# A gated delta-rule scan with the triangular inverse doubled in four groups a pair, and a scaled identity at its entry

## What was changed

- The transposition group T is gone. The block of the inverse that it turned is computed in its transposed form by one more 32x32 product a matrix, beside Z0; VectorE writes it scaled into `T`, and ScalarE copies the diagonal blocks of `T` (`diagonal`) one chunk ahead. So there are four groups a pair, at other places; Z1 writes to another bank and one of its two copies goes to ScalarE (`spread_second`).
- The values are handed to VectorE by heads, four tiles each, and read at places 5 and 9 in place of 11 and 12.
- The state S is multiplied by its decay on ScalarE; VectorE adds the increment of both heads in one operation.
- In the second pass the logs beyond the diagonal are masked on GpSimd, by addition, in place of a maximum on VectorE.
- At the entry the last row tile's layer norm and square go in two halves, and the last two tiles are turned by a product with an identity scaled by the row's factor; ScalarE writes the scaled tiles for blocks 4 to 7 later.

The diff, cut to its core (declarations of semaphores and counts of waits elsewhere are left out):

```diff
@@ -1430,14 +1431,18 @@
                         nc.scalar.activation(w.hi[0][:], raw[0][:], ACT.Copy).then_inc(early_hi, 1)
-                    act.wait_ge(normed, t + 1)
-                    act.wait_ge(sum_ok, 2 * TT + t)
-                    nc.scalar.activation(junk[:], resid[:, t, :], ACT.Square, accum_out=row_f[:, t:t + 1])\
-                        .then_inc(sum_ok, 1)
+                    for n, cols in enumerate(PARTS_OF[t]):
+                        act.wait_ge(normed, t + n + 1)
+                        act.wait_ge(sum_ok, 2 * TT + t + n)
+                        nc.scalar.activation(junk[:, cols], resid[:, t, cols], ACT.Square, scale=D_MODEL ** -0.5,
+                                             accum_out=(row_f, att_f)[n][:, t:t + 1]).then_inc(sum_ok, 1)
                     if t < TT - 1:
...
                         act.wait_ge(factor_ok, ROW_FACTOR[t])
-                        nc.scalar.activation(tok[:, t, 0:D_MODEL], resid[:, t, :], ACT.Copy, scale=row_f[:, t:t + 1])
+                        if t == TT - 2:
+                            nc.scalar.activation(tok[:, t, 0:P], ident, ACT.Copy, scale=row_f[:, t:t + 1])
+                        else:
+                            nc.scalar.activation(tok[:, t, 0:D_MODEL], resid[:, t, :], ACT.Copy, scale=row_f[:, t:t + 1])
@@ -1483,8 +1488,20 @@
             def last_factor(t):
+                nonlocal steps
                 pool.wait_ge(sum_ok, 2 * TT + t + 1)
-                rsqrt(row_f[:, t:t + 1], row_f[:, t:t + 1], 1.0 / D_MODEL, EPS2)
+                pool.wait_ge(pool_step, steps)
+                row = row_f[:, t:t + 1]
+                nc.gpsimd.tensor_scalar(row, row, 1.0, EPS2, ALU.mult, ALU.add).then_inc(pool_step, 1)
+                steps += 1
+                pool.wait_ge(pool_step, steps)
+                if t == TT - 1:
+                    pool.wait_ge(sum_ok, 2 * TT + t + 2)
+                    nc.gpsimd.tensor_tensor(row, row, att_f[:, t:t + 1], ALU.add).then_inc(pool_step, 1)
+                    steps += 1
+                    pool.wait_ge(pool_step, steps)
+                nc.gpsimd.tensor_tensor(row, row, half_neg[:, 0:1], ALU.pow).then_inc(factor_ok, 1)
@@ -1640,8 +1657,9 @@
                     own.wait()
-                    nc.vector.scalar_tensor_tensor(out=resid[:, t, :], in0=resid[:, t, :], scalar=ln_f[:, t:t + 1],
-                                                   in1=row_b[:], op0=ALU.mult, op1=ALU.add).then_inc(normed, 1)
+                    for cols in PARTS_OF[t]:
+                        nc.vector.scalar_tensor_tensor(out=resid[:, t, cols], in0=resid[:, t, cols], scalar=ln_f[:, t:t + 1],
+                                                       in1=row_b[:, cols], op0=ALU.mult, op1=ALU.add).then_inc(normed, 1)
                 dve.wait_ge(early_hi, 1)
@@ -1879,7 +1896,7 @@
-            return psZ[:, grp, :] if j else ps[:, 6 + grp, :]
+            return psA[:, grp, :] if j else ps[:, 6 + grp, :]
@@ -1887,12 +1904,10 @@
         BLOCK_PAIRS = ((slice(0, 32), slice(32, 64)), (slice(64, 96), slice(96, P)))
-        PARTS = (("V", 0), ("Z", 0), ("T", 0), ("V", 1), ("Z", 1))
-        PRODUCTS_AT = {1: ("Z", 0), 5: ("T", 0), 9: ("V", 1), 13: ("Z", 1)}
-        COPIES_AT = {3: (("Z", 0, 0),), 4: (("Z", 0, 1),), 7: (("T", 0, 0),), 8: (("T", 0, 1),),
-                     14: (("Z", 1, 0), ("Z", 1, 1))}
+        PARTS = (("V", 0), ("Z", 0), ("V", 1), ("Z", 1))
+        PRODUCTS_AT = {1: ("Z", 0), 5: ("V", 1), 9: ("Z", 1)}
+        COPIES_AT = {1: ((0, 0), (0, 1)), 4: ((0, 2),), 12: ((1, 0),)}
         TURNS_AT = {3: (0, 1), 4: (2, 3), 7: (4, 5), 8: (6, 7)}
-        CLIPS_AT = [(0, 5), (0, 14), (2, 14)]
         EXPS_AT = [(1, 2), (2, 2), (3, 6)]
@@ -2037,8 +2052,13 @@
                     pe.wait_ge(h_ok, e - 3)
+                    pe.wait_ge(xn_ok, 3)
                 for t in tiles:
-                    tr = nc.tensor.transpose(ps[:, 4 + e % 4, t * P:(t + 1) * P], xn[:, t, e * P:(e + 1) * P], ident)
+                    out = ps[:, 4 + e % 4, t * P:(t + 1) * P]
+                    if t < TT - 2 or e >= 4:
+                        tr = nc.tensor.transpose(out, xn[:, t, e * P:(e + 1) * P], ident)
+                    else:
+                        tr = nc.tensor.matmul(out, resid[:, t, e * P:(e + 1) * P], xn[:, t, 0:P], start=True, stop=True)
                 return tr
@@ -2200,21 +2221,22 @@
                         if j:
-                            pe.wait_ge(v_out, at(i, 4, j - 1, 2 + grp + 1))
+                            pe.wait_ge(v_out, at(i, 4, j - 1, 4))
+                        if j > 1:
+                            pe.wait_ge(u_ok2, at(i, 3, j - 1, 3))
+                            pe.wait_ge(u_second, at(i, 1, j - 1, 1))
                     else:
-                        pe.wait_ge(t_out, at(i, 2, j, q - 2))
-                elif kind == "Z":
+                        pe.wait_ge(u_ok2, at(i, 3, j, 2))
+                        pe.wait_ge(t_out, at(i, 1, j, 1))
+                        pe.wait_ge(t_diag, at(i, 2, j, 2))
+                        pe.wait_ge(zeros, i + 2)
+                else:
                     pe.wait_ge(v_out, at(i, 4, j, q))
...
                     else:
-                        pe.wait_ge(u_ok2, at(i, 4, j, 2))
+                        pe.wait_ge(u_ok2, at(i, 3, j, 2))
                         pe.wait_ge(ux_ok, at(i, 4, j, 4))
-                        if j:
-                            pe.wait_ge(vr_ok, at(i, 2, j, grp + 1))
-                else:
-                    pe.wait_ge(u_ok2, at(i, 4, j, 2))
-                    pe.wait_ge(ux_ok, at(i, 4, j, 2))
                 for c in range(TT):
@@ -2228,13 +2250,13 @@
                                                   start=True, stop=True)
-                    elif kind == "Z":
+                    else:
                         for even, odd in BLOCK_PAIRS:
...
                                                   start=True, stop=True)
-                    else:
-                        mm = nc.tensor.transpose(out[UP, 0:64], U[j % 2][UP, m, 0:64], ident[UP, 0:64])
-                mm.then_inc({"V": v_made, "Z": z_made, "T": t_made}[kind], 1)
+                        even, odd = BLOCK_PAIRS[0]
+                        mm = nc.tensor.matmul(out[odd, 0:32], Uc[odd, 8 * j + m, :], V0[odd, m, :], start=True, stop=True)
+                mm.then_inc({"V": v_made, "Z": z_made}[kind], 1)
@@ -2243,7 +2265,7 @@
                     for h in range(2):
-                        pe.wait_ge(s_ok, at(i, 5, j, S_COUNT[c] + (h - 1 if c > 1 and j + 1 < HB else 0)))
+                        pe.wait_ge(s_ok, at(i, 3, j, c))
                         mm = nc.tensor.matmul(ks_of(j)[:, h, :], st[:, slot, 1, cols], S[:, h, :], start=True, stop=True)
@@ -2251,10 +2273,12 @@
                     pe.wait_ge(st_in[slot], i * 128 + 32 * (j // 2 + 3))
+                if c == 0:
+                    pe.wait_ge(u_ok2, at(i, 3, j, 3))
+                    pe.wait_ge(u_second, at(i, 1, j, 1))
                 fill(4 * c)
...
                     pe.wait_ge(vr_ok, at(i, 2, j, 2))
-                    pe.wait_ge(u_ok2, at(i, 4, j, 4))
                 if c or j or i:
@@ -2433,7 +2457,7 @@
                                     double(i, j + 1, *PRODUCTS_AT[n], grp)
-                            if n == 15 and j + 2 < HB:
+                            if n == 13 and j + 2 < HB:
                                 for grp in range(2):
@@ -2499,6 +2523,9 @@
             for e in range(KT):
+                if e == 4:
+                    for t in (TT - 2, TT - 1):
+                        nc.scalar.activation(xn[:, t, :], resid[:, t, :], ACT.Copy, scale=row_f[:, t:t + 1]).then_inc(xn_ok, 1)
                 if e == 5:
@@ -2649,6 +2690,12 @@
                                              scale=dsel[:, 0, 2 * j + h, c:c + 1]).then_inc(qt_ok, 1)
+                    if c < TT - 1:
+                        act.wait_ge(ks_made, at(i, 3, j, c))
+                        act.wait_ge(s_ok, at(i, 3, j, c))
+                        for h in range(2):
+                            nc.scalar.activation(S[:, h, :], S[:, h, :], ACT.Copy,
+                                                 scale=dsel[:, 2, 2 * j + h, c:c + 1]).then_inc(s_faded, 1)
                 fill(4 * c)
@@ -2703,9 +2750,11 @@
                     evacuate(i, 0, "V", 0, grp)
+                diagonal(i, 0)
                 expand(i, 0)
...
                     evacuate(i, 0, "V", 1, grp)
+                spread_second(i, 0)
                 for grp in range(2):
@@ -2719,10 +2768,14 @@
                                 expand(i, j + 1)
-                            if n == 9:
+                            if n == 1:
+                                diagonal(i, j + 1)
+                            if n == 6:
                                 for grp in range(2):
                                     evacuate(i, j + 1, "V", 1, grp)
-                            if n == 15 and j + 2 < HB:
+                            if n == 12:
```

(119 more changed lines are left out.)

5 lines of the change are left out of this document (1 added, 4 removed).

## The computation

```python
def gated_deltanet(h, w_in, conv_w, a_log, dt_bias, norm_w, w_out):
    ...
    kb = k * beta[..., None]
    a_mat = jnp.where(strict, jnp.einsum('bhncd,bhnsd->bhncs', kb, k) * decay, 0.0)
    eye = jnp.eye(cs, dtype=f32)
    l_mat = a_mat + eye
    t_mat = lax.linalg.triangular_solve(l_mat, jnp.broadcast_to(eye, l_mat.shape), left_side=True,
                                        lower=True, unit_diagonal=True)
    u = jnp.einsum('bhncs,bhnsd->bhncd', t_mat, v * beta[..., None])
    w = jnp.einsum('bhncs,bhnsd->bhncd', t_mat, kb * jnp.exp(gc)[..., None])
    qk = jnp.where(lower, jnp.einsum('bhncd,bhnsd->bhncs', q, k) * decay, 0.0)
    ...
    def step(state, inp):
        qd, qkc, uc, wc, kd, gl = inp
        v_new = uc - jnp.einsum('bhcd,bhde->bhce', wc, state)
        o = jnp.einsum('bhcd,bhde->bhce', qd, state) + jnp.einsum('bhcs,bhse->bhce', qkc, v_new)
        state = state * gl[..., None, None] + jnp.einsum('bhcd,bhce->bhde', kd, v_new)
        return state, o
    ...

def second_block(...):
        ...
        hdn = rms_norm_2(x, norm_g[i]) * (1.0 + scale[:, None, :]) + shift[:, None, :]
        ...
        x = x + gate[:, None, :] * y
    return rms_norm_2(x, final_g)
```

## Baseline

| what | value |
|---|---|
| median of 3 runs | 1032.76 us |
| the profiled execution's own time | 1038.04 us |
| its span | 1036.1 us |
| mean granted TensorE clock | 0.99 |
| TensorE busy | 1009.2 us (97%) |
| TensorE weight loads busy | 817.8 us (79%) |
| VectorE busy | 645.3 us (62%) |
| ScalarE busy | 432.6 us (42%) |
| GpSimd busy | 194.0 us (19%) |

### One profiled run, no edit

How to read it: one execution, slowest core, us unless ns; L and a number is a source line. 1 busy time by engine, 2 the same in 40 slices (tenths; PEclk the granted TensorE clock), 3 DMA queues, 4 the chain that set the end, 5 groups by cost and what they waited for, 6 DMA issues and landing times. The chain is left out here.

```text
span 1036.1 us, 14695 instructions
## 1 busy us (share of the span) xinstructions
PE 1009.2 (97%) x5678; PEld 817.8 (79%) x5678; DVE 645.3 (62%) x1075; ACT 432.6 (42%) x875; POOL 194.0 (19%) x166
## 2 busy tenths in 40 slices
PE   8999999999999999999999999999999898999997
PEld 5888888888776677788878888888888788878886
DVE  4254566622237778767836866686497778967726
ACT  4222323423258863342524343455423556135432
POOL 0011000000001253100100001201103456114692
PEclk9999999999999999999999999999999999989999
DMA  9267634232414262142414346544333223133402
GB/s 320 81 224 258 229 113 151 82 122 82 154 41 113 78 204 91 62 142 82 167 59 146 122 160 229 181 139 144 104 143 123 63 81 103 44 119 100 167 2 81
DMA packets 60820, 132.25 MB, mean 128 GB/s; under 512 B 6096, under 2 KB 6480, under 8 KB 60624
## 3 DMA queue, kind: packets, MB, share of 16 engines
q1 hardware_dynamic: 58304, 118.67, 34.0%
q0 software_dynamic: 2304, 12.58, 3.4%
q10 hardware_dynamic: 144, 0.07, 0.0%
HBM read 117.09 MB, written 14.22 MB: 127 GB/s over the span
## 5 line engine op out<-in xcount | busy, mean ns | idle before, releaser
L289 DVE TENSOR_TENSOR w_lo<-raw,w_hi 128x2048 fp32r<-128x2048 f32 x56 | 132.0, 2356 | 211.6 <-ACT w_hi L285 195.7
L285 ACT ACTIVATE w_hi<-raw 128x2048 fp32r<-128x2048 f32 x51 | 97.4, 1912 | 194.8 <-PE projections_ps L125 156.9
L123 PE MATMUL projections_ps<-projections_x_hi,w_hi 128*128 128x512 f32 x208 | 81.1, 390 | 0.4 <-ACTq L649 0.4
L125 PE MATMUL projections_ps<-projections_x_hi,w_lo 128*128 128x512 f32 x208 | 80.9, 389 | 0.0
L124 PE MATMUL projections_ps<-projections_x_lo,w_hi 128*128 128x512 f32 x208 | 80.9, 389 | 0.0
L123 PE MATMUL projections_ps<-w_hi,projections_x_hi 128*128 128x512 f32 x192 | 74.9, 390 | 0.0
L125 PE MATMUL projections_ps<-w_hi,projections_x_lo 128*128 128x512 f32 x192 | 74.7, 389 | 0.0
L124 PE MATMUL projections_ps<-w_lo,projections_x_hi 128*128 128x512 f32 x192 | 74.7, 389 | 0.0
L246 DVE SCALAR_TENSOR_TENSOR resid<-resid,mixer_cw 128x512 f32<-128x512 f32 x96 | 64.9, 746 | 0.0
L123 PE MATMUL projections_ps<-w_hi,output_m_hi 128*128 128x512 f32 x128 | 51.2, 400 | 1.8 <-DVE resid L1572 0.8
L750 POOL TENSOR_TENSOR tok<-tok,attention_recip 128x512 f32<-128x512 f32 x8 | 8.3, 1042 | 229.9 <-DVE attention_recip L839 229.9
(11 more groups left out here) (371 smaller groups left out, 2421.5 us busy)
## 6 DMA issues: line engine op xcount, KB each, us to landing
raw<-in_w_in SPq DMA_DIRECT2D x26, 1024.0 KB, 5.0
raw<-in_gdn_w_in SPq DMA_DIRECT2D x24, 1024.0 KB, 5.1
tok<-in_ada_w POOLq DMA_DIRECT2D x16, 768.0 KB, 6.3
raw<-in_w_out SPq DMA_DIRECT2D x8, 1024.0 KB, 5.0
qkv_kept<-mixer_ring SPq DMA_DIRECT2D x8, 1024.0 KB, 4.2
mixer_st<-qkv_kept SPq DMA_DIRECT2D x32, 256.0 KB, 2.9
raw<-in_gdn_w_out SPq DMA_DIRECT2D x7, 1024.0 KB, 5.6
resid<-in_att_bias SPq DMA_DIRECT2D x16, 256.0 KB, 2.7
```

The source lines that it names most:

```text
L123: nc.tensor.matmul(out, w_hi, x_hi, start=first, stop=False, skip_group_check=True)
L125: return nc.tensor.matmul(out, w_lo, x_hi, start=False, stop=last, skip_group_check=True)
L285: self.nc.scalar.activation(self.hi[s][:], self.raw[s][:], ACT.Copy).then_inc(self.hi_ready, 1)
L289: engine.tensor_tensor(self.lo[s][:], self.raw[s][:], self.hi[s][:], ALU.subtract)\
```

## Forecast, written ahead of the run

The prediction took the kernel as bound by TensorE, 97% busy. Scan 5.0 us less and entry 1.2 us more summed to 3.8 us less, 1029.0 us, with 1024.5 to 1034.0 us as the range.

## Timing with the edit

The kernel needs nearly the same time, 0.37% more.

The change made the kernel slower: 1037.04 us (median of 6 runs, 1035.75 to 1037.71) against 1032.97 us for the kernel before in the same runs, a ratio of 1.0037 with a 95% interval of 1.0025 to 1.0050. That is 4.1 us.

The account below looks back on a forecast made before the run.

Parts of the forecast that it names:

- strongest way to be slower: State's update waits for ScalarE, late behind diagonals and exponentials; these and entry stalls lower the granted clock: 1036 us; slower 0.14.
- 1.2 us more: Entry: first transpositions about 1.3 us forward, against 2 to 3 us of stall; net 1.2 us more.
- 2 to 3 us of stall: Entry: ScalarE scales two 1024-column tiles, about 1.06 us each, behind its fourth evacuation, before TensorE turns the fifth block.
- The gain of 1.3 us: Entry: last row's square in halves and a 128-wide scaled identity bring the first transposes about 1.3 us forward.
- 5.0 us were expected: Scan: total of its work, order, round-trip, copy and mask terms, 5.0 us less.
- 3.6 us less work on TensorE: Scan: 64 transposes removed, 5.1 us; 64 new 32x32 products at 23 ns added, 1.5 us; all on the path.
- a bubble of 0.3 us each: Scan: a 1.14 us group leaves each pair's last chunk, others move one chunk ahead; six pairs gain 1.8 us.
- One round trip less ahead of each pass: Ahead of each pass: one round trip from TensorE through VectorE goes, about 0.7 us twice, 1.4 us.
- The two copies ahead of the state's copy in chunk 0: Scan, chunk 0: two copies of about 0.42 us delay the state's copy; half hidden, six times 0.4, 2.4 us back.
- The mask taken off VectorE: Scan: a mask taken off VectorE between two updates gives about 0.6 us.
- moving the state's multiplication to ScalarE starts the next product no earlier: Scan: one 256-wide addition replaces two 128-wide operations (0.60 us in all); no gain, next product already began after first head.
- the stall at the exponentials stays: ScalarE's stall of 1.9 us at the exponentials stays, so nothing is gained there.

## Review

### Why the prediction was wrong

The prediction was 1029.0 us, 3.8 us less than before, with 1036 us as its strongest way to be slower. Measured: 1037.04 us, 4.1 us more.

**The main cause is the new entry.** With the entry put back and all else of the change kept, the kernel took 1031.27 us, 5.8 us less. The new entry has TensorE turn the last two row tiles by a product with a scaled identity, and has ScalarE write the scaled tiles afterwards, two operations of 2.19 us together, behind its fourth evacuation. TensorE needs them for the fifth block, before its first product with weights. It waited 3.5 us, and the clock granted to it was 0.57 of full speed over 510 to 516 us, where the kernel before has 1.00. With the copies removed (all blocks turned by the product) both went, and the time was 1032.26 us.

**The entry: the stall was foreseen, its price was not.** The prediction put the entry at 1.2 us more, from 2 to 3 us of stall less 1.3 us that the first transpositions would come earlier. The step that failed is this sum.
- The stall was 3.5 us, over the range; the kernel before had none at that place.
- The gain of 1.3 us is absent. From the start of the first block's last transpositions to the first one of the second block, 7.79 us passed before (495.30 to 503.09) and 7.79 us after (495.03 to 502.82). The rows' squares did end 0.3 us sooner by that measure (the last at 500.70 us), but GpSimd, which makes the factor from them, was held: its operation on 128 numbers, 0.19 us in its three other places, took 1.01 us beside a subtraction on VectorE, and an added operation took 0.21 us. Without the hold the factor would have come about 0.3 us sooner, an estimate from these rows (an addition of 0.21 us and a power of 0.55 us behind the last square), so most of the 1.3 us was not there to be had.
- The low clock was named only in the strongest way to be slower, and had no term in the sum. It cost 2.43 us in the 12 products of 512 columns after the wait, which took 5.27 us for 2.84 us.
- The price of the products with the identity had no term either. Beside transpositions, two tiles turned so make a block of 0.58 us where four transpositions take 0.35 us, both at full clock, so about 0.9 us for the four blocks, an estimate.

Together 3.24 us of lateness at the first product with weights and 2.43 us of low clock are the 5.7 us by which this stretch grew, where the sum had 1.2 us. The division differs between executions: with the new entry on the old scan the wait was 3.0 us, the 12 products lost 1.07 us, and the stretch still grew by 5.5 us. The Trainium skill, in "TensorE: Matmul & The Clock Gate" (Part 1: The HAM clock gate), has the low level as the default and lets activity release it; the trace agrees, as the clock fell while TensorE was idle and rose during the dense products. With the wait for the copies gone the level from 510 us on was 1.00 again.

**The scan: 5.0 us were expected, 1.8 us came.** 1.8 us is the changed scan with the old entry (1031.27 us) against the kernel before, ratio 0.9982 (0.9972 to 0.9993).
- The prediction had 3.6 us less work on TensorE, "all on the path": transpositions of 5.1 us less new products of 1.5 us. It failed in both halves. The path: the transpositions between the chunks ran in the time in which TensorE waited for VectorE anyway; with three quarters of them left out, the kernel before took 1032.15 us for 1033.03 us, and its chunk 1 was as long as ever (3.64 for 3.63 us). The amount was off the other way: the new products, put down at 23 ns each, lengthened their group from 0.69 to 0.70 us only, so TensorE was relieved of about 5 us, and the time still did not follow.
- It had six pairs lose a bubble of 0.3 us each by the new order of the groups. All changes together took one pair of the second scan from 14.67 to 14.42 us: it gains 0.82 us at its end and loses 0.54 us in chunk 1, where a group of 1.11 us now stands in a wait that had room for 0.63 us. The next pair lost 0.11 us. That a group can cost at its new place had no term.
- One round trip less ahead of each pass was to give 0.7 us each. From the first transposition of values to the first product of queries and state 12.2 us passed before the first scan (788.0 to 800.23) and 12.5 us after (793.4 to 805.88). The chain is one group shorter, but V1 now waits for three operations of VectorE, 1.1 us in two waits. From scan to scan, at full clock, 66.54 us passed with the changed scan and 66.67 us with the old one without most of its transpositions: 0.1 us.
- The two copies ahead of the state's copy in chunk 0 did cost TensorE a wait, 1.1 us in six, where 2.4 us were put down.
- The mask taken off VectorE was to give 0.6 us, and that came. Of 1.22 us, it stood ahead of the state's update in one chunk (802.32 us), whose interval was 4.21 us where the same one of other pairs was 3.63 us; in the changed scan it is 4.17 us, as in other pairs.
- That moving the state's multiplication to ScalarE starts the next product no earlier was right: with the update back on VectorE, head by head, the changed scan took 1031.32 us against 1031.27 us.
- That the stall at the exponentials stays was right too, 1.8 us for 1.9 us. But the interval in which they lie grew, from 5.73 us with the old scan (behind the new entry) to 6.41 us with the changed one (with the update on VectorE), both at full clock: ScalarE first makes its copies of the diagonal blocks, 0.85 us, and starts the exponentials 0.69 us later after the product of queries and state. The state's update, which the prediction's way to be slower had waiting for ScalarE there, is not the cause: the interval was 7.27 us with the update behind the exponentials and 7.49 us with it on VectorE ahead of them, both with a stretch at half clock.

### What to carry to other kernels

Work that is taken from an engine that is busy 97% of the time is worth something only where no wait for another engine lies at the same place: compare the end of the operation that the next instruction needs with the start of that instruction before pricing the removed work. When an operand is made available in a cheap form first and in full later, the full form gets a deadline of its own: price the place of that late work in its engine's order, and, as here (5.27 us for 2.84 us), the products after the wait at the low clock. When an operation is moved to another engine, keep the grain of the handover: with an update of 0.60 us in two halves TensorE started after 0.40 us, and the kernel took 1031.32 us; with TensorE waiting for both halves it took 1032.92 us.

### What the runs showed of the hardware

A short operation of GpSimd can be held while a long one of VectorE runs. In the changed kernel (start us, us, engine):

```profile
499.71 1.22 DVE L1664 TENSOR_TENSOR w_lo<-raw,w_hi 128x1024 fp32r<-128x1024 f32 x1
499.97 1.01 POOL L1495 TENSOR_SCALAR row_f<-row_f 128x1 f32<-128x1 f32 x1 [1.20 <-ACT output_junk L1437]
```

The same GpSimd instruction took 0.19 us three other times. Here it began while a VectorE operation with two inputs in SBUF ran, and ended at 500.98 us, 0.05 us after that one (500.93). With the entry put back it ran after the subtraction, in 0.19 us; with the new entry on the old scan it took 1.00 us again. The Trainium skill, "SBUF — State Buffer", section "Who interferes with whom", lets a VectorE instruction with two SBUF inputs contend with a GpSimd instruction that reads SBUF. The traces agree: GpSimd was done 0.05 us after VectorE.

The low clock after the wait did not cost a fixed amount. The wait for the copies was 3.5 us in the changed kernel and 3.0 us in the kernel before with the new entry, and the granted clock from 510 to 516 us was 0.57 and 0.72. The time at half clock over 502 to 518 us was nearly the same, though: by the mean clocks (0.79 and 0.79) about 6.7 us in both, in one stretch or in two, against 3.5 us (0.89) in the three traces without the wait. What differed is how much of it fell on the dense products.

Stretches at half clock also came and went between executions at the same work: between 912 and 931 us the mean clock was 0.73 in the profile of the kernel before, 0.91 for the same scan behind the new entry, and 1.00 for the changed kernel. They go with the spread of the kernel before, 1031.19 to 1041.54 us in 27 runs: its fastest run has a mean granted clock of 0.999 and its slowest 0.987. By an estimate from these means (0.012 of 1040 us) the difference in clock alone can make up to about 12 us, and the two times differ by 10.35 us.
